# Prefix convolutions of a gated DeltaNet layer: two items at once on the four quarters of the matmul array

### Which function is being tuned?

```python
u = rms_norm(h, mix_norm_gain[layer])
proj = u @ w_in[layer]
aq, ak, av, dqkv, dgate, da, db = jnp.split(proj, SPLITS, axis=-1)
...
dqkv = causal_short_conv(dqkv, dn_conv_w[layer])      # 1536 channels: q, k, v of 4 heads of 128
dq, dk, dv = jnp.split(dqkv, 3, axis=-1)
...
o_dn = gated_delta_rule(...)                          # chunked recurrence over the sequence
...
def causal_short_conv(x, w):
    L = x.shape[1]
    xp = jnp.pad(x, ((0, 0), (CONV_K - 1, 0), (0, 0)))
    y = xp[:, 0:L] * w[0]
    for j in range(1, CONV_K):
        y = y + xp[:, j:j + L] * w[j]
    return jax.nn.silu(y)
```

### Which lines change?

In the superblocks of the prefix, items are taken in pairs. Step 0 of four has the whole projection of the first, step 1 that of the second, step 2 the convolution of both, and step 3 neither. The convolution's weights are diagonal, so only the diagonal 64 x 64 quarters are filled; the change runs the two of the first item on the diagonal quarters and the two of the second on the off-diagonal ones, 16 matmuls of 64 x 64 weights and 512 columns. The halves of odd items come out crossed, so the columns of their projection weights and their taps are rolled by 64 on the host, and odd items of the other superblocks (p below 8) use crossed quarters too, one item at a time.

```diff
+                def paired(q):
+                    return ITEMS[q][0] == "f" and ITEMS[q][1] < SPRE
...
-                    for a in range(a0, a1):
-                        PROJ[a] = (q, a - a0, a1 - a0)
-                    if k_ != "g":
-                        COPY[a1 - 1] = q
                     if k_ == "f":
                         last[p_] = q
-                        CONV[a1] = q
-                    if k_ != "h":
-                        SILU[a1] = q
+                    if not paired(q):
+                        PROJ[a0] = ((q, 0, 8),)
+                        if k_ != "g":
+                            COPY[a0] = q
+                        if k_ == "f":
+                            CONV[a1] = q
+                        if k_ != "h":
+                            SILU[a1] = q
+                    elif p_ % 2 == 0:
+                        a0 = 16 * s_ + 2 * p_
+                        PROJ[a0] = ((q, 0, 8),)
+                        PROJ[a0 + 1] = ((q + 1, 0, 8),)
+                        cv = a0 + 2
+                        COPY[cv - 2] = q
+                        COPY[cv - 1] = q + 1
+                        CONV[cv] = q
+                        SILU[cv] = q
+                        SILU[cv + 1] = q + 1
...
                     def convolve(q):
                         kind, s, p, a0, a1 = ITEMS[q]
-                        e.wait_ge(s_prw, NPW[q])
+                        two = paired(q)
+                        e.wait_ge(s_prw, NPW[q + 1 if two else q])
...
-                        for j in range(4):
-                            m = e.matmul(ps[q % 2][:, 0:512], lhsT=dgw[:, p, j, :], rhs=prw[:, p, j:j + 512], start=(j == 0), stop=(j == 3))
+                        if two:
+                            for j in range(4):
+                                st_ = dict(start=(j == 0), stop=(j == 3))
+                                e.matmul(ps[q % 2][LO, 0:512], lhsT=dgw[LO, p, j, LO], rhs=prw[LO, p, j:j + 512], **st_)
+                                m = e.matmul(ps[q % 2][HI, 0:512], lhsT=dgw[HI, p, j, HI], rhs=prw[HI, p, j:j + 512], **st_)
+                                if j == 3:
+                                    m.then_inc(s_pc, 1)
+                                e.matmul(ps[1 - q % 2][HI, 0:512], lhsT=dgw[LO, p + 1, j, LO], rhs=prw[LO, p + 1, j:j + 512], **st_)
+                                m = e.matmul(ps[1 - q % 2][LO, 0:512], lhsT=dgw[HI, p + 1, j, HI], rhs=prw[HI, p + 1, j:j + 512], **st_)
+                        elif p < 8 and p % 2:
+                            for j in range(4):
+                                st_ = dict(start=(j == 0), stop=(j == 3))
+                                e.matmul(ps[q % 2][HI, 0:512], lhsT=dgw[LO, p, j, LO], rhs=prw[LO, p, j:j + 512], **st_)
+                                m = e.matmul(ps[q % 2][LO, 0:512], lhsT=dgw[HI, p, j, HI], rhs=prw[HI, p, j:j + 512], **st_)
+                        else:
+                            for j in range(4):
+                                m = e.matmul(ps[q % 2][:, 0:512], lhsT=dgw[:, p, j, :], rhs=prw[:, p, j:j + 512], start=(j == 0), stop=(j == 3))
                         m.then_inc(s_pc, 1)
...
                             if a in CONV:
                                 convolve(CONV[a])
-                            if a in PROJ:
-                                project(*PROJ[a])
+                            for x_ in PROJ.get(a, ()):
+                                project(*x_)
...
                             if a in CONV:
                                 halo(CONV[a])
+                                if paired(CONV[a]):
+                                    halo(CONV[a] + 1)
...
+    for f in (5, 7, 9, 11):
+        cwf[:, f] = np.roll(cwf[:, f], 64, axis=0)
...
+    for c0 in (2176, 2432, 2688, 2944):
+        w_in[:, c0:c0 + 128] = np.roll(w_in[:, c0:c0 + 128], 64, axis=1)
```

More of the change, by code:

```diff
@@ L544, in decays, with project @@
                         m.then_inc(s_pde, 1)
-                    def project(q, k, w):
+                    def project(q, k0, k1):
                         kind, s, p, a0, a1 = ITEMS[q]
@@ L549, in project @@
                         U = uT[s % 2]
-                        if k == 0:
+                        if k0 == 0:
                             if q == first_item(s):
@@ L566, in project @@
                         if kind == "h":
[L567 to L572, removed]
+                            for i in range(4):
+                                for kt in range(8):
+                                    m = e.matmul(bank[:, 4 * i:4 * i + 4], lhsT=Wc(kt, 1536 + 128 * i, 1664 + 128 * i), rhs=U[:, kt, 508:512],
+                                                 start=(kt == 0), stop=(kt == 7))
+                            m.then_inc(s_pj, 1)
                             return
-                        for kt in range(8 * k // w, 8 * (k + 1) // w):
+                        for kt in range(k0, k1):
                             if kind == "g":
@@ L579, in project @@
                                 m = e.matmul(bank[:, 0:512], lhsT=Wc(kt, c0, c0 + 128), rhs=U[:, kt, :], start=(kt == 0), stop=(kt == 7))
-                        if k == w - 1:
+                        if k1 == 8:
                             m.then_inc(s_pj, 1)
@@ L588, in convolve @@
                         if PREV[q] is None:
-                            e.wait_ge(s_dgw, p + 1)
+                            e.wait_ge(s_dgw, p + 2 if two else p + 1)
                         if PREV[q] is not None:
-                            e.wait_ge(s_hl, NCV[PREV[q]])
-                        for j in range(4):
-                            m = e.matmul(ps[q % 2][:, 0:512], lhsT=dgw[:, p, j, :], rhs=prw[:, p, j:j + 512], start=(j == 0), stop=(j == 3))
+                            e.wait_ge(s_hl, NCV[PREV[q + 1 if two else q]])
+                        if two:
[15 more added lines that the diff above has]
+                                m = e.matmul(ps[q % 2][:, 0:512], lhsT=dgw[:, p, j, :], rhs=prw[:, p, j:j + 512], start=(j == 0), stop=(j == 3))
                         m.then_inc(s_pc, 1)
@@ L1999, in _small @@
     cwt = inp["dn_conv_w"][0]
-    s[:, 24:72] = np.transpose(cwt.reshape(4, 12, 128), (2, 1, 0)).reshape(128, 48)
+    cwf = np.transpose(cwt.reshape(4, 12, 128), (2, 1, 0)).copy()
+    for f in (5, 7, 9, 11):
+        cwf[:, f] = np.roll(cwf[:, f], 64, axis=0)
+    s[:, 24:72] = cwf.reshape(128, 48)
     s[:, 72] = np.tile(inp["att_q_gain"][0], 2)
@@ L2024 @@
     bias = _bias_table(inp["rel_bias"][0])
+    w_in = inp["w_in"][0].copy()
+    for c0 in (2176, 2432, 2688, 2944):
+        w_in[:, c0:c0 + 128] = np.roll(w_in[:, c0:c0 + 128], 64, axis=1)
     in_maps = []
@@ L2033 @@
         in_maps.append({
-            "xs": xsn, "xsT": np.ascontiguousarray(xsn.T), "sel": sel, "w_in": inp["w_in"][0], "w_out": inp["w_out"][0], "w_ff1": inp["w_ff1"][0],
+            "xs": xsn, "xsT": np.ascontiguousarray(xsn.T), "sel": sel, "w_in": w_in, "w_out": inp["w_out"][0], "w_ff1": inp["w_ff1"][0],
             "w_ff2": inp["w_ff2"][0], "cst": cst, "biasT": bias, "small": _small(inp, j),
```

### What did one profiled run look like?

One profiled execution on the slowest core, in us unless ns is written; L12 is line 12 of the kernel. 1 busy time (PEld: TensorE's weight loads), 2 busy tenths in 40 slices (PEclk: granted clock), 3 DMA queues, 4 the chain that ended last, 5 costly groups with the idle time before them and its releaser, 6 DMA issues. The chain is left out here.

```text
span 1614.5 us, 47280 instructions; the slowest of 8 cores (1491.3 to 1614.5 us)
## 1 busy us (share of the span) xinstructions
PE 1405.2 (87%) x17288; PEld 851.4 (53%) x17288; DVE 746.5 (46%) x1437; ACT 825.2 (51%) x1522; POOL 817.3 (51%) x1094
## 2 busy tenths in 40 slices
PE   0578999999999999999999864888887799999998
PEld 0235555655555556556555553334443586677563
DVE  1336666766666666656556787223244301000101
ACT  2445666666766667666556665545545342242220
POOL 2654677556775666756544342986421362243230
PEclk9998999999999999999999885999998899999999
DMA  6734332223322233323020230565668602012101
GB/s 189 237 117 119 94 100 87 67 81 94 97 91 67 81 94 119 94 67 120 16 66 2 79 86 23 180 205 153 198 209 270 216 24 79 14 67 79 53 15 65
DMA packets 56980, 165.92 MB, mean 103 GB/s; under 512 B 6048, under 2 KB 6304, under 8 KB 55712
## 3 DMA queue, kind: packets, MB, share of 16 engines
q1 hardware_dynamic: 56736, 162.70, 32.3%
HBM read 145.90 MB, written 16.78 MB: 101 GB/s over the span
## 5 line engine op out<-in xcount | busy, mean ns | idle before, releaser
L579 PE MATMUL ps<-uA,WW 128*128 128x512 bf16 x1120 | 289.9, 390 | 17.6 <-ACT WW L689 17.6
L1883 POOL TENSOR_TENSOR aT<-rz 128x256 bf16<-128x256 f32 x192 | 119.1, 623 | 182.4 <-ACT rz L1831 182.0
L579 PEld LDWEIGHTS ps<-uA,WW 128*128 128x128 bf16 x1120 | 108.0, 100 | 136.8 <-issue 33.3
L593 PE MATMUL ps<-prw,dgw 128*128 128x512 bf16 x560 | 149.4, 390 | 17.7 <-ACT prw L739 16.8
L633 ACT ACTIVATE ABt<-ps 128x1024 bf16<-128x1024 f32 x128 | 130.7, 1021 | 53.4 <-PE ps L389 39.8
L748 ACT ACTIVATE thb<-ps 128x512 f32<-128x512 f32 x152 | 90.7, 596 | 128.6 <-PE ps L593 128.3
L739 ACT ACTIVATE prw<-ps 128x512 bf16<-128x512 f32 x140 | 83.4, 596 | 116.0 <-PE ps L579 115.4
L1050 POOL TENSOR_TENSOR uA<-xTq,rbc 128x1024 bf16<-128x1024 f32 x60 | 141.3, 2355 | 0.0
L1831 ACT ACTIVATE rz<-ps 128x256 f32<-128x256 f32 x192 | 73.3, 384 | 115.7 <-PE ps L1778 107.8
L784 DVE TENSOR_TENSOR XY<-ps,XY 128x512 bf16<-128x512 f32 x160 | 109.8, 686 | 26.2 <-PE ps L417 25.0
L1000 POOL TENSOR_TENSOR KV<-KV,sc 128x512 bf16<-128x512 bf16 x64 | 66.5, 1039 | 84.5 <-DVE KV L804 84.5
(11 more groups left out here) (277 smaller groups left out, 3613.9 us busy)
## 6 DMA issues: line engine op xcount, KB each, us to landing
xTq<-xsT SPq DMA_DIRECT2D x62, 512.0 KB, 4.0
stgA<-w_ff SPq DMA_DIRECT2D x58, 512.0 KB, 5.2
xtok<-xs SPq DMA_DIRECT2D x56, 512.0 KB, 3.7
cqT<-w_in SPq DMA_DIRECT2D x15, 512.0 KB, 5.4
xTq<-w_in SPq DMA_DIRECT2D x12, 512.0 KB, 4.4
xres<-xs SPq DMA_DIRECT2D x12, 512.0 KB, 6.5
out<-xres SPq DMA_DIRECT2D x12, 512.0 KB, 5.7
hr<-out SPq DMA_DIRECT2D x12, 512.0 KB, 4.2
```

What stands on the lines that cost most here:

```text
L579: m = e.matmul(bank[:, 0:512], lhsT=Wc(kt, c0, c0 + 128), rhs=U[:, kt, :], start=(kt == 0), stop=(kt == 7))
L593: m = e.matmul(ps[q % 2][:, 0:512], lhsT=dgw[:, p, j, :], rhs=prw[:, p, j:j + 512], start=(j == 0), stop=(j == 3))
L1883: e.tensor_tensor(out=aT[ob % 2][:, ft, :], in0=rz[z % 2][:], in1=rz[z % 2][:], op=ALU.mult).then_inc(s_aT, 1)
```

### How fast was the old version?

| | before |
|---|---|
| time, median of 3 runs | 1617.95 us |
| the profiled execution's own time | 1616.01 us |
| its span (slowest core, 3) | 1614.5 us |
| span of the fastest core (4) | 1491.3 us |
| PE busy on core 3 | 1405.2 us (87%), 17288 matmuls |
| PE weight loads | 851.4 us (53%) |
| VectorE, ScalarE, GpSimd busy | 746.5, 825.2, 817.3 us |
| convolution matmuls of core 3 (line 593) | 560, 149.4 us busy |
| projection matmuls of core 3 (line 579) | 1120, 289.9 us busy |
| granted clock, core 3, core 1 | 0.957, 0.964 of 2.4 GHz |

### What was predicted before the run?

TensorE was taken to bound the prefix. Convolution savings, less half of 0.86 us a tile returning as waiting, put core 1 near 1595 and core 3 near 1592 us; some 4 us more gave 1600 us, range 1586 to 1620.

### Did it help?

Slower: a run takes 6.8% more time than it did.

The changed kernel takes 1727.89 us (median of 4 runs, 1724.92 to 1728.66), 1.068 times the kernel before (95% interval 1.065 to 1.070): slower by over 2%.

A forecast was written before the change was run, and what follows sets the result against it.

The forecast's parts named there:

- TensorE is what bounds the kernel in this stage: Core 3's prefix: TensorE was taken as the limit, with the convolution line idle only 5.1 us in 400 us.
- Four quarters stream at once, and a pair saves 0.86 us: Prefix convolution: sixteen quarter matmuls take the time of four whole ones, saving at most 45 us on core 3.
- Core 1 becomes the last core: At the end, core 1 at 1587 us outlasts core 3 at 1570 us, capping the gain near 27 us.
- Half of the 0.86 us of work that leaves the fourth step comes back as waiting: Prefix token tiles: with the fourth step emptied, half of 0.86 us per tile was estimated to return as waiting.
- The strongest way to the other side: Prefix convolution: quarters sharing rows don't overlap, convolution stays 1.72 us, waiting adds 0.4 us a tile; 1639 us in all.

### Why was the prediction wrong?

The prediction was 1600 us (1586 to 1620), with a chance of 0.07 for slower by over 2%; measured were 1727.89 us, 1.068 times the kernel before.

**The main cause** is the new order of steps, not the quartered matmuls. In each tile of 128 tokens the changed kernel has two whole projections in the first two steps, the convolution of two items in the third, and neither in the fourth. A pair's convolution holds both of the PSUM banks that projections and convolutions share, so no projection can run behind it, and TensorE has nothing to cover the way from the convolution through ScalarE's tanh and VectorE's SiLU multiply and the copies and sums of the triangular inverse queued with them. With the new steps and whole-array convolutions the kernel took 1706.66 us (ratio 1.058 to the kernel before, timed beside it); with the old steps and quartered convolutions, one item at a time, 1624.94 us (1.009). On core 3, TensorE's waits rose from 26 to 77 us in 400 us, and the clock fell from about 0.99 to 0.88 in the same stretch.

Point by point:

- *TensorE is what bounds the kernel in this stage.* Right for the kernel before, where it was idle 3.7 of 50.6 us in a superblock of the prefix (512 tokens, four tiles). In the changed kernel it is idle 11.6 of 60.7 us, and the chain over the other engines sets the pace there.
- *Four quarters stream at once, and a pair saves 0.86 us.* Right: 0.90 us instead of 1.72 us a pair.
- *Core 1 becomes the last core.* Wrong, since the saving didn't reach the end: core 3 stayed the slowest, and cores lost by the length of their prefix.
- *Half of the 0.86 us of work that leaves the fourth step comes back as waiting, 0.43 us a token tile.* This is the step that failed. A superblock has 7.9 us more idle time of TensorE (mean of ten), 2.0 us a tile, between four and five times as much. The estimate took the missing work for the size of the gap. But behind a convolution in the kernel before stood 1.7 us of projections in two steps, and the chain that they covered has its own length. In one place of the changed kernel, the longest, the last convolution matmul starts at 497.72 us and TensorE resumes with its XY (the inverse's running sum) at 502.65; 1.28 us of that are a ScalarE table load that stands between the convolution and its tanh once a superblock. The trace of the kernel before showed the same chain behind its convolutions: between 300 and 700 us ScalarE's tanh waited 57.5 us for convolutions and VectorE's SiLU 105.1 us for the tanh. None of it was added up.
- *The clock had no term in the sum.* After a gap of 3.48 us the eight matmuls of a projection took 3.12 us in place of 1.89, at a granted clock of 0.50. The superblock grew by 10.1 us; 7.9 us are idle time, the quarters give back 3.3, and so the rest of the work takes 5.5 us longer at the lower clock. Eight useless matmuls in each fourth step brought the ratio from 1.068 down to 1.060 and the superblock from 60.7 to 58.1 us; the projections that had taken 2.83 to 3.38 us in the changed kernel took 1.89 to 2.21 us. So the clock is part of the loss. The term that the sum left at nothing comes to about two thirds of the new waiting.
- *The strongest way to the other side: quarters that share rows do not stream at once, 1639 us.* It named the wrong mechanism. The right one, the empty step, stood in the same paragraph at a fifth of its price.

What the single links are worth is only partly settled. VectorE's sum put ahead of the SiLU gave 1714.24 us (ratio 1.063): the wait passed to ScalarE's copy behind the same tanh. Half a projection moved back into the fourth step gave 1702.99 us (1.056): it waits for the bank that the SiLU has yet to read. Both SiLUs moved behind the inverse's work on both queues gave 1677.00 us (1.042), so their place in the queues is worth about 2.5 of the 6.8%; of the 3.5 us a superblock that it saved, 1.0 us was idle time and 2.5 us busy time, at a clock of 0.92 in place of 0.88. In that kernel an operation of 128 x 32 elements on VectorE, 0.19 us in the kernel before, took 4.77 us beside GpSimd's products; moving it away gave 1689.61 us (1.047), because ScalarE then waited for its result. The last 4% over the kernel before are therefore not traced to one link.

### What carries over to other kernels?

Work on the busiest engine that stands between a producer and its consumer is also cover: before moving it, add up the chain that it hides on the other engines' in-order queues, table loads included, and compare it with what is left in that place. A fusion that takes both buffers of a pair gives up this cover even when its own time halves. When one wait is taken away and the time hardly moves, look for the next queue behind the same producer, and give a gap on TensorE a second price, that of the clock after it.

### What did the runs show of the hardware?

Four matmuls of 64 x 64 weights and 512 columns on the four quarters of the array, two of them on each half of the rows, start within 10 ns on the first tap and within 40 ns on the others, and take the time of one: four taps in 0.90 us. The two that read different halves of the rows write the same PSUM bank.

After gaps of 3.48 us, and of 1.93 and 1.44 us shortly after each other, the granted clock was 0.50, and it was back at 1.00 after about 5 us of work (0.50 from 503 to 506 us and 0.61 up to 508.3; 0.50 and 0.54 from 485 to 491 us). After a gap of 1.20 us that ended at 469.10 us, with TensorE busy from 464 us up to it, the clock was 0.50 from 471 to 473 us. In the kernel before a gap of 1.37 us that ended at 480.02 us left it at 1.00 for the whole superblock (461.90 to 512.76 us). So the length of a gap alone did not tell here whether the clock fell.

VectorE's nz, 128 x 32 float32 with both inputs in SBUF, took 0.19 us as a rule before (median of ten) and with the old steps and quartered convolutions, 2.70 us in the changed kernel and 4.76 us with the SiLUs moved (medians). Where nz took 0.19 us, the operation of the same size behind it (zp) took 1.06 us (median). In the last case nz was issued at 451.39 us, when a GpSimd instruction had 0.17 us to go, and outlasted five more. The Trainium skill, page "SBUF — State Buffer", section "Who interferes with whom", states that a VectorE instruction with two SBUF inputs contends with a GpSimd instruction that reads SBUF. The same section of the Trainium skill states, of VectorE's two-port modes, that whichever of the two engines issues first gets the shared pair of ports for the whole instruction. The trace agrees that VectorE is held up, and shows it held across several GpSimd instructions in a row.
